# Two-layer hybrid trunk on 8 cores: load order, gates on output tiles, and layers joined without a barrier

## The diff under test

Seven edits. (1) SyncE loads all of x without waiting; GpSimd issues the two ada_w parts after the scaling of groups 1 and 2. (2) In layer 0, transposes are evicted unmodulated and rescaled in place by ScalarE (even blocks) and VectorE (odd blocks). (3) The four `later` products leave the convolution stage, and all 16 follow in the second half. (4) The load that brings a convolution block back is issued by ScalarE. (5) Output weights load straight to bfloat16, and the gate multiplies each output tile on VectorE before the addition to x. (6) Layer 1's transposes are products with the identity that write every fourth column in float32; evictions read contiguously and are shared by ScalarE and VectorE. (7) The barrier goes: layer 1's buffers are laid out anew, and the last group's transposes run inside layer 1's first steps.

```diff
         for tt in range(NT):
-            if tt in (4, 8):
-                e.wait_ge(ada_in[tt // 4 - 1], 64)
             e.dma_start(out=xs[:, tt, :], in_=x_c[rem(tt)]).then_inc(xy_moved[tt], 16)
...
-            if co >= 0 and j == 3:            # SyncE
-                for k in range(4):
-                    e.wait_ge(c_out[k], 16 * (co + 1))
-                e.dma_start(out=cTb[:, co, :]..., in_=c_d[co]...)
...
+        def rows_back(cc):                    # ScalarE
+            for j in range(4):
+                e.wait_ge(c_out[j], 16 * (cc + 1))
+            e.dma_start(out=cTb[:, cc, :]..., in_=c_d[cc]...).then_inc(sem["c_moved"], 16)
...
+                if m >= 6 and m % 4 == 2:
+                    rows_back(m // 4 - 1)
...
-        modulation()
-        transposes(0, 0, xn0[0])
+        for tg in range(4):
+            transposes(0, tg, xn0[tg % 2])
+        for part in range(2):
+            modulation(part)
...
-                    mm = e.transpose(out=bankb[pb][:, j * 128:(j + 1) * 128], ...)
+                    if l == 0:
+                        mm = e.transpose(out=bankb[pb][:, j * 128:(j + 1) * 128], in_=src, identity=ident)
+                    else:
+                        mm = e.matmul(banks[pb][:, j:512:4], lhsT=src, rhs=ident, start=True, stop=True, ...)
...
-            if n in LATER_AT:
-                later(LATER_AT[n], 4 + (n - CONV_LAG + 1) % 2)
...
-            if 4 <= n - LATER_Z + 4 < len(LATER):
-                later(n - LATER_Z + 4, 6 + (n - LATER_Z) % 2)
+            if 0 <= n - LATER_Z < len(LATER):     # LATER_Z 7 -> 2
+                later(n - LATER_Z, 6 + n % 2)
             t4, k = divmod(n - TURN_LAG, 8)
-            if t4 >= 0 and k < 4:
+            if 0 <= t4 < 3 and k < 4:
                 transposes(1, t4, xn1, (2 * k, 2 * k + 1))
...
-        e.drain().then_inc(sem["end_l0"], 1)   # on four engines
-        e.wait_ge(sem["end_l0"], 4)
...
         for t in range(STEPS):
             if item_at(t):
                 project(t)
+            if 0 <= t - LAST_TURN < 4:            # LAST_TURN = 4
+                transposes(1, 3, xn1, (2 * (t - LAST_TURN), 2 * (t - LAST_TURN) + 1))
...
-            e.activation(out=hT[:, c, tg * 512:(tg + 1) * 512].rearrange("p (i j) -> p j i", j=4),
-                         in_=bankb[6 + c % 2][:, 0:512].rearrange("p (j i) -> p j i", j=4), ...)
+            e.activation(out=hT[:, c, tg * 512:(tg + 1) * 512], in_=banks[6 + c % 2][:, :], ...)
...
         for n in range(TAIL):                 # VectorE
+            m = n - OUT_LAG
             if n < 32:
                 normalised(n)
             if 1 <= n < 33:
                 gate_product(n - 1)
-            if 0 <= n - OUT_LAG < 32:
-                residual(n - OUT_LAG)
+            if n < 32:
+                normalised_sum(n)
+            if 0 <= m < 32:
+                gated_out(m)
+                residual(m)
...
+        def gated_out(n):
+            e.wait_ge(sem["out_mm"], n + 1)
+            ...
+            e.tensor_tensor(out=og0[:, :], in0=banks[4 + n % 2][:, :],
+                            in1=gate_rep[:, 0, half * 512:(half + 1) * 512], op=ALU.mult).then_inc(sem["og"], 1)
...
         load_w(0)                             # GpSimd
         for tg in range(4):
             norm_scale(0, tg, xn0[tg % 2])
-            if tg == 1:
-                load_w(1)
+            if 1 <= tg < 3:
+                load_ada(tg - 1)
+        load_w(1)
...
-        for kc in (1, 3, 4, 5, 6, 7):
-            e.wait_ge(wo0_in[kc % 4], 16 * (kc // 4 + 1))
-            e.tensor_tensor(out=wog0[:, kc, :], in0=stg0[kc % 4], in1=gate_rep[:, 0, :], op=ALU.mult)
+        for kc in range(8):
+            e.dma_start(out=wo0s[:, kc, :], in_=wo0_d[kc * 128:(kc + 1) * 128, :]).then_inc(sem["wo0_in"], 16)
```

More of the change, by code:

```diff
@@ L86 @@
 Z_AHEAD, OUT_LAG, TURN_LAG = 6, 9, 22
-TAIL = TURN_LAG + 8 * 3 + 4
+TAIL = TURN_LAG + 8 * 2 + 5
+LAST_TURN = 4
 LATER = [(0, 2, j) for j in range(4)] + [(1, part, j) for part in range(3) for j in range(4)]
-LATER_AT = {2 * k + 6: k for k in range(4)}
-LATER_Z = 7
+LATER_Z = 2
 GATES_BEFORE = [0]
@@ L262, in build @@
     S2 = ar.alloc([S], F32)
-    t1 = [ar.alloc([512], F32) for _ in range(2)]
+    t1 = ar.alloc([512], F32)
+    og0 = ar.alloc([512], F32)
     t2 = [ar.alloc([512], F32) for _ in range(2)]
@@ L266, in build @@
     szt = [ar.alloc([512], BF16) for _ in range(4)]
-    wog0 = ar.alloc([8, D], BF16)
+    wo0s = ar.alloc([8, D], BF16)
     ar.reset()
-    uT = ar.alloc([S], BF16)
     q0 = [ar.alloc([S], BF16) for _ in range(2)]
     k0 = ar.alloc([S], BF16)
+    VT = ar.alloc([S], BF16)
+    sqt = [ar.alloc([512], BF16) for _ in range(2)]
+    sdt = [ar.alloc([512], F32) for _ in range(2)]
     qr = {(g, h): ar.alloc([NREG, 512], BF16) for g in (1, 2) for h in range(2)}
     kr = {g: ar.alloc([NREG, 512], BF16) for g in (1, 2)}
+    w1sl = w1sl + [ar.alloc([8, 128], BF16) for _ in range(4)]
+    assert ar.off <= mark0
+    ar.reset(mark0)
+    P0 = [ar.alloc([31 * 128], BF16) for _ in range(2)]
+    uT = ar.alloc([S], BF16)
     Vt = [ar.alloc([16, 192], BF16) for _ in range(3)]
     Em = [top_em0, ar.alloc([6, 256], BF16)]
-    w1sl = w1sl + [ar.alloc([8, 128], BF16) for _ in range(6)]
+    w1sl = w1sl + [ar.alloc([8, 128], BF16) for _ in range(2)]
     sz1 = gate_rep[:, 0, :].bitcast(BF16)
-    sqt = [ar.alloc([512], BF16) for _ in range(2)]
-    sdt = [ar.alloc([512], F32) for _ in range(2)]
-    P0 = [ar.alloc([31 * 128], BF16) for _ in range(2)]
     PT = [ar.alloc([512], BF16) for _ in range(4)]
@@ L286, in build @@
     ot = ar.alloc([512], F32)
-    VT = ar.alloc([S], BF16)
-    wog1 = [w1sl[i].rearrange("p a b -> p (a b)") for i in (0, 1, 2, 3, 4, 5, 6, 7)]
-    stg1 = [q0[0].bitcast(F32), k0.bitcast(F32)]
+    wo1s = [w1sl[i].rearrange("p a b -> p (a b)") for i in (0, 1, 2, 3, 4, 5, 6, 7)]
+    og1 = [ot, rd]
     def sp_program(e):
@@ L389, in columns, with modulation @@
             return mm
[L391 to L399, removed]
+        def modulation(part):
+            e.wait_ge(ada_in[part], 64)
+            if part == 0:
+                e.wait_ge(sem["sc2h"], 1)
+            take(part, "modT", part + 1)
+            for j in range(4):
+                mm = columns(adaslot[part][j], part, 4 * j)
+            mm.then_inc(sem["mod_mm"], 1)
         def later(k, b):
@@ L495, in out_tile0 @@
             if n == 0:
-                e.wait_ge(sem["wog_pool"], 6)
-                e.wait_ge(sem["wog_dve"], 2)
+                e.wait_ge(sem["wo0_in"], 128)
             pb = 4 + n % 2
-            take(pb, "x_add", n + 1)
+            take(pb, "og", n + 1)
             for kc in range(8):
                 mm = e.matmul(banks[pb][:, :], lhsT=cTb[:, kc, tt * 128:(tt + 1) * 128],
-                              rhs=wog0[:, kc, (n % 2) * 512:(n % 2 + 1) * 512], start=(kc == 0), stop=(kc == 7))
+                              rhs=wo0s[:, kc, (n % 2) * 512:(n % 2 + 1) * 512], start=(kc == 0), stop=(kc == 7))
             mm.then_inc(sem["out_mm"], 1)
@@ L647, in pe_program @@
                 pb = 4 + n % 4
-                take(pb, "x_add", 32 + n + 1)
+                take(pb, "og", 32 + n + 1)
                 for kc in range(8):
@@ L651, in pe_program @@
                     mm = e.matmul(banks[pb][:, :], lhsT=src[:, 512 * (tt // 4) + tt % 4:512 * (tt // 4 + 1):4],
-                                  rhs=wog1[kc][:, half * 512:(half + 1) * 512], start=(kc == 0), stop=(kc == 7))
+                                  rhs=wo1s[kc][:, half * 512:(half + 1) * 512], start=(kc == 0), stop=(kc == 7))
                 mm.then_inc(sem["out_mm"], 1)
@@ L691, in act_program, with hT_scale @@
         e.activation(out=sc2[:, :, 1], in_=cT[:, :], func=AF.Silu).then_inc(sem["silu_c"], 1)
-        norm_stats(0, xn0[0])
-        norm_stats(1, xn0[1])
+        for tg in range(4):
+            norm_stats(tg, xn0[tg % 2])
+        def hT_scale(tg):
+            if tg == 0:
+                e.wait_ge(sem["modA"], 1)
+            for c in range(0, 8, 2):
+                dst = hT[:, c, tg * 512:(tg + 1) * 512]
+                e.wait_ge(sem["hT_raw"], 8 * tg + c + 1)
+                e.activation(out=dst, in_=dst, func=AF.Identity,
+                             scale=modA[:, 0, c:c + 1], bias=modT[:, 0, c:c + 1]).then_inc(sem["hT_act"], 1)
+        def rows_back(cc):
+            for j in range(4):
+                e.wait_ge(c_out[j], 16 * (cc + 1))
+            e.dma_start(out=cTb[:, cc, :].rearrange("p (q i) -> p q i", q=16),
+                        in_=c_d[cc].rearrange("(q a) g i -> (a g) q i", a=8)).then_inc(sem["c_moved"], 16)
+        hT_scale(0)
         e.wait_ge(sem["vecs_in"], 16)
         for n in range(32 + CONV_LAG):
+            if n < 3:
+                hT_scale(n + 1)
             if n < 32:
@@ L744, in act_program @@
             t4, k = divmod(n - TURN_LAG, 8)
-            if t4 >= 0 and k < 4:
+            if 0 <= t4 < 3 and k < 4:
                 hT_evict(t4, 2 * k)
```

(94 more changed lines are left out.)

102 lines of the change are left out of this document (34 added, 68 removed).

## The program it belongs to

```python
for layer in range(2):                       # x: (8, 2048, 1024), one sequence per core
    shift, scale, gate = split(silu(c) @ ada_w[layer] + ada_b[layer], 3)
    h = rms_norm(x, norm_g[layer]) * (1.0 + scale) + shift
    if layer == 0:                           # Conformer convolution
        val, glu_gate, z = split(h @ a_w_in, 3)
        u = causal_depthwise_conv31(val * sigmoid(glu_gate)) + conv_b
        u = silu(layer_norm(u, ln_g, ln_b))
        y = (u * silu(z)) @ a_w_out
    else:                                    # three dilated attention groups, 16 heads of 64
        q, k, v (3 groups), z = h @ b_w_in
        o = merge of causal windows (128,1), (512,4), (2048,16), QK-norm, ALiBi
        y = (o * silu(z)) @ b_w_out
    x = x + gate * y                         # gate: one value per column of y
```

## The kernel as it stood

| | before |
|---|---|
| median of 3 runs, us | 1375.12 |
| profiled execution, us | 1366.09 |
| its span on the slowest core, us | 1364.4 |
| TensorE matmuls, busy us (share) | 1149.9 (84%) |
| VectorE, busy us (share) | 776.0 (57%) |
| ScalarE, busy us (share) | 823.4 (60%) |
| GpSimd, busy us (share) | 184.6 (14%) |
| mean granted TensorE clock, slowest core | 0.956 |

### One profiled run, no edit

The page is one execution under the profiler, slowest core; times in us unless marked ns, Lnnn a source line. Parts: engine busy times, 40 slices in busy tenths (PEclk is TensorE's granted clock), DMA queues, the critical chain, the costliest instruction groups (busy, mean ns, idle before and its releaser), DMA issues.

```text
span 1364.4 us, 27215 instructions; the slowest of 8 cores (1346.2 to 1364.4 us)
## 1 busy us (share of the span) xinstructions
PE 1149.9 (84%) x8866; PEld 674.5 (49%) x9024; DVE 776.0 (57%) x1272; ACT 823.4 (60%) x1340; POOL 184.6 (14%) x190
## 2 busy tenths in 40 slices
PE   0578779728987699999998999999999999998788
PEld 0335445404443246556556556556556556556444
DVE  1345546456764245665665666656656756757633
ACT  2331122304488667877877877877877877787500
POOL 2232323240311200000000000000000000004100
PEclk9989899968998799999999999999999999999789
DMA  9946766564700310220220220220221221203323
GB/s 177 251 99 134 154 146 140 123 185 81 120 1 0 59 30 11 48 51 10 47 52 10 47 51 13 44 51 16 42 51 17 40 51 17 40 9 109 124 93 154
DMA packets 73445, 98.97 MB, mean 73 GB/s; under 512 B 38336, under 2 KB 47328, under 8 KB 73312
## 3 DMA queue, kind: packets, MB, share of 16 engines
q0 software_dynamic: 19728, 44.67, 20.1%
q1 hardware_dynamic: 53584, 52.57, 13.1%
HBM read 121.42 MB, written 20.46 MB: 104 GB/s over the span
## 4 chain that ended last, share of the span: by engine, by line
PE 62%; DMA 12%; ACT 11%; issue 9%; DVE 4%; SPq 1%; POOL 1%; ACTq 0%; DVEq 0%; POOLq 0%
PE bank L574 27%; DMA conv_in<-arena 7%; PE bank L561 6%; PE bank L602 5%; PE bank L651 4%; PE bank L541 4%; PE bank L625 4%; DMA arena<-ada_w 4%; PE bank L449 3%; PE bank L487 3%; PE bank L501 2%; PE bank L620 2%; ACT arena L758 2%; ACT arena L768 2%; ACT hT L685 1%
## 5 line engine op out<-in xcount | busy, mean ns | idle before, releaser
L574 PE MATMUL bank<-hT,arena 128*128 128x512 bf16 x1946 | 486.9, 382 | 5.5 <-ACT hT L685 0.8
L574 PEld LDWEIGHTS bank<-hT,arena 128*128 128x128 bf16 x2048 | 200.6, 100 | 184.5 <-issue 4.3
L789 ACT ACTIVATE arena<-bank 128x512 bf16<-128x512 f32 (+1 forms) x320 | 179.6, 561 | 31.0 <-PE bank L602 30.7
L758 ACT ACTIVATE arena<-bank,epsb 128x512 f32<-128x512 f32 x192 | 131.9, 687 | 109.8 <-PE bank L541 105.0
L1038 DVE SCALAR_TENSOR_TENSOR arena<-bank,gq,arena 128x512 bf16<-128x512 f32 x96 | 84.8, 883 | 159.9 <-ACT arena L761 159.9
L561 PE MATMUL bank<-arena,hT 128*128 128x128 bf16 x2048 | 135.2, 219 | 6.1 <-issue 5.5
L602 PE MATMUL bank<-arena 128*128 128x256 bf16 (+1 forms) x768 | 119.4, 251 | 22.2 <-ACT arena L789 22.0
L761 ACT ACTIVATE arena<-arena 128x512 f32<-128x512 f32 x192 | 121.1, 631 | 18.1 <-ACT arena L758 0.7
L449 PE MATMUL bank<-hT,arena 128*128 128x512 bf16 x503 | 123.4, 401 | 7.2 <-DVE hT L884 6.2
L561 PEld LDWEIGHTS bank<-arena,hT 128*128 128x128 bf16 x2048 | 125.2, 106 | 8.0
L768 ACT ACTIVATE arena<-bank 128x512 bf16<-128x512 f32 x192 | 112.8, 588 | 22.0 <-PE bank L574 20.6
(11 more groups left out here) (98 smaller groups left out, 1418.0 us busy)
## 6 DMA issues: line engine op xcount, KB each, us to landing
arena<-w POOLq DMA_DIRECT2D x80, 256.0 KB, 4.5
arena<-ada_w POOLq DMA_DIRECT2D x24, 512.0 KB, 6.4
xs<-x SPq DMA_DIRECT2D x16, 512.0 KB, 13.3
arena<-wo SPq DMA_DIRECT2D x16, 512.0 KB, 4.3
y<-xs SPq DMA_DIRECT2D x16, 512.0 KB, 2.6
arena<-w POOLq DMA_DIRECT2D x8, 512.0 KB, 6.5
conv_in<-arena SPq DMA_DIRECT2D x32, 128.0 KB, 4.5
arena<-conv_in SPq DMA_DIRECT2D x32, 128.0 KB, 2.7
```

What stands on the lines that cost most here:

```text
L574: mm = e.matmul(banks[b][:, :], lhsT=w[:, dc, :], rhs=hT[:, dc, r * 512:(r + 1) * 512], start=(dc == 0), stop=(dc == 7))
L758: e.activation(out=sdt[n % 2][:, :], in_=banks[4][:, :], func=AF.Ln, scale=1.0 / 64, bias=epsb[:, 0:1]).then_inc(sem["ln_q"], 1)
L789: e.activation(out=dst, in_=banks[5][:, 0:tot], func=AF.Exp).then_inc(sem["pexp"], 1)
```

## A guess before measuring

Layer 0 was taken as bound by waits more than by TensorE; gains 14 + 15 + 9 + 13 + 14 - 1 = 64 us from about 1372 gave 1308, taken as 1313 us because chained gains rarely add fully, range 1288 to 1343.

## Timing with the edit

New time over old: 1.0066, so slower.

The changed kernel takes 1378.13 us (median, 1372.95 to 1489.48), the kernel before in the same comparison 1370.99 us: a ratio of 1.0066, 95% interval 1.005 to 1.0083. It is slower by 0.7%, where 4% faster was forecast. Four of the 40 executions (1433 us and more) fell in a slower state, at a lower granted clock, and the ratio leaves them out.

What follows compares the result with a forecast made beforehand.

Steps and rivals of the forecast that it cites:

- layer 0's second half: Layer 0 after the convolution: gain 9 from the staged weight's wait, plus net 12 to 14 from evictions less gate products.
- the front: Kernel start through four projection tiles: loads, modulation and rescaling, then tiles without DMA gaps, to about 84 us; gain 14.
- the convolution: Layer 0's convolution, 110 to 235 us: return load to ScalarE's queue, four ada_w products leave; gain 15 of 19 idle us.
- 22 us of gate products, of which I charge 8 to the path: Layer 0's second half: VectorE gets 32 gate products of about 0.69 us, 22 us, only 8 lengthening the path.
- The evictions' part of that term: Layer 0's second half: ScalarE's strided 1465 ns evictions become contiguous, perhaps 700 ns each, and are split with VectorE.
- strongest way to the other side: VectorE's added products and evictions set a longer step in layer 0's second half, front gains nothing: 1385 us; slower, chance 0.03.
- 13 MB, an estimated 60 us: Front: x tiles, two ada_w parts and first weights are 13 MB, loaded in an estimated 60 us.
- the staged output weight: Start of layer 0's second half: the 8.52 us wait for staged wo0 goes, with GpSimd's gating products; gain 9.
- The join: Between layers: the wait of some 16 us from last output tile to layer 1's first product hides among projections; gain 14.
- The end: Kernel's end: pays about 1 us for the split gate and addition.

## Looking back

### Why the prediction was wrong

The forecast was 1313 us, from gains of 64 us; the kernel became 0.7% slower (1378.13 against 1370.99 us).

**The main cause** is the order of VectorE's and ScalarE's turns in layer 0's second half, around the new gate product. Between the first normalising operation and the last output tile the kernel after takes 189.2 us on its slowest core, the kernel before 151.1: 38 us lost, where the forecast had a gain of 12 to 14. Of the 74 us between the sum of 64 gained and the 10 lost in the traces, this makes 51, the front 15 and the convolution 10. With two reorderings alone, every product kept (the transpose bank emptied ahead of the output tile on VectorE, the z tile's SiLU ahead of the other on ScalarE), the kernel takes 0.9887 of the time before (0.9853 to 0.9922), against 1.0066: about 1.8% of 1371, some 24 us (26 in the traces), lay in nothing but order. The rest of the 51 are a gain from the evictions that never came and a wait for ada_w, both below.

**The step that failed** is "22 us of gate products, of which I charge 8 to the path". It priced an operation by its length. Put alone into the kernel before, the products cost 13.5 us of this half (9.6 to output tile 21, 3.9 after) and a ratio of 1.0081. What counts is the loop an operation lies in:

- *Up to output tile 21.* Before, a step took 4.0 us, most of it TensorE's own tiles. The product lengthens a loop through VectorE's normalising, two SiLUs and the z tile to 9.1 us for two steps: 96.8 us instead of 84.2. The z tile's SiLU put first, all else kept, gives 88.3.
- *From tile 21,* when the z tiles are done. Half the evictions moved to VectorE, behind an addition that waits for the output tile, while TensorE's next transposes wait for that eviction. TensorE stands 2.0 us for each, and on the slowest core it works at a lower clock there (0.75 granted), so that an output tile takes 3.4 us instead of 1.9: 6.4 us a tile, 46.9 us for the stretch instead of 29.3. Half of the turns on all cores are at the upper level and take 4.85 us; the stretch is 40.2 to 47.2 us on the eight cores, before 28.7 to 29.4. With the eviction ahead of the output tile it is 31.1 us on the slowest core, and the ratio 0.9937 (0.9912 to 0.9961).

**The evictions' part of that term**, the 20 to 22 us that leave a net gain of 12 to 14 beside the 8 charged, is seen in no run. An eviction fell from 1465 ns to 768 on ScalarE and 805 on VectorE, but even with both reorderings output tiles 0 to 31 take 117.3 us, before 113.4. The chain of the kernel before holds 12 us of evictions between these two tiles; they left it, and other waits stand in their place. What the new evictions are worth alone was not tried.

The prediction named the right danger, VectorE's fixed turn setting a longer step, as its strongest way to the other side, and gave slower by over 2% only 0.03. It spoke of load, 22 us of products. VectorE was never full: 72.69 of 96 us busy in the first stretch, 21.90 of 48 in the second. Leaving the gate product out wins 2.1 points (0.9855), which looks like load; but on the slowest cores two fifths of that come from one loop that shortens from 9.1 to 8.2 us (9.7 us in all) and three fifths from the other, which shortens by one product and runs at the upper clock (14.4 us), and the reorderings win almost as much with every product kept.

The Trainium skill (TensorE: Matmul & The Clock Gate, "HAM oscillation — how this bites in real kernels") describes a loop in which TensorE waits for transfers between short bursts and each burst starts at the lower clock. The second loop agrees in part: its waits of 2.0 us are for VectorE, half of its turns have an output tile at 3.4 us (0.75 granted on the slowest core), and the other half keep the upper level, 1.93 us, with waits as long.

**The front gained nothing** where 14 us were forecast: the fifth projection tile's sigmoid starts at 98.1 us, before at 97.4. I took the 97.4 us for the fourth tile's; in the traces the fourth starts at 93.98 before and at 94.64 after, where 84 was forecast. The term that failed is "13 MB, an estimated 60 us", and in it the bytes. The rate held: 217 GB/s over the first 70 us, 218 before. But the transfers issued in the first 75 us add up to 15.3 MB, since the second block of weights (0.5 MB), the gate biases (1.0), the convolution's taps (0.4) and small tables (0.2) come in too, and 15.3 MB at 218 GB/s are 70 us. The last ada_w block lands at 71.2 us, and the modulation waits for it. The rest held: 23.4 us from there to the fourth sigmoid, 24 in the forecast. (Within the 70 us the counted rate falls from 259 to 168 GB/s once x is in and mostly ada_w is left, which is read as float32 and written as bfloat16; the mean is the same as with the two mixed.)

**The convolution gained 4.7 us** where 15 were forecast. I read the slowest transfers of the chain as SyncE's wait for four stores. SyncE's own waits in 97 to 266 us of the kernel before are

```profile
SPq L320 <- DMA conv_in<-arena: 87.9, 28, 7.9
...
SPq L325 <- DMA conv_out<-arena: 4.1, 5, 1.8
```

in total, times, longest. The moved wait (L325) was 4.1 us; the wait for u's own store ahead of its return load (L320) stays, at 99.1 us after. A row of the chain names the transfer, not the reason. How the 4.7 us divide between the moved load and the ada_w products that left was not tried.

**Two terms held.** From the convolution's end to the first normalising operation 7.9 us went with the staged output weight, against 9. The join gained 13.2 us against 14: 3.0 us lie between the last output tile and layer 1's first product, 16.1 before. The end, +0.5, was given 1.

**One cost was missed.** The four ada_w blocks taken out of the convolution meet the others, and from the first normalising operation to output tile 0 it takes 45.5 us instead of 37.7, with ada_w waits of 6.0, 10.8 and 6.2 us in the chain, before one of 5.0. With the products three steps later (and both reorderings) this stretch takes 37.0 to 41.2 us on the eight cores, against 42.3 to 45.9 with the reorderings alone, so most of that cost is the early start. The ratio was 0.9917 all the same, because output tiles 0 to 21 took 6.9 us more: one addition of VectorE there lasted 5.25 us instead of 0.69, beside four operations of GpSimd. What the later start is worth without that meeting is open.

### What to carry to other kernels

Before an operation is added to an engine's fixed order, follow both sides of its wait: which engines need something that stands behind it in the turn, and what it waits for that they make. An engine's busy share, 46 to 76% here, doesn't show such a loop, while the chain of waits shows it, as a pattern that goes round the engines with a fixed period; an operation that waits for another engine belongs behind all that this engine is waiting for. A chain that is one engine alone (3.9 us a step here) may hide a loop hardly shorter: with the product alone put in, two steps of the same order took 8.7 us instead of 7.9. Where a price is bytes over a rate, count every transfer that shares the queues in that time: 15.3 MB here, not 13.

### What the runs showed of the hardware that was not expected

- TensorE's clock took either level in one loop of one kernel. In the changed kernel's second loop TensorE waits 2.0 to 2.1 us for VectorE in each turn; 16 of 32 turns take 4.85 us with an output tile at 1.93 us, the upper level, and 16 take 6.1 to 6.5 us with one at about 3.4 us, the lower. Without the gate product (waits of 1.2 us) all 32 turns take 4.0 to 4.2 us, at the upper level. So 0.8 us less work in a turn won 0.9 us where the clock was up already, and up to 2.5 us where it was down. What chooses the level was not found.
- A VectorE addition of 128x512 float32 with both inputs in SBUF takes 0.69 us alone and 2.64 us beside GpSimd's gating products of the kernel before (L1199, mean 2599 ns). The kernel before, timeline:

```profile
292.06 2.64 DVE L974 TENSOR_TENSOR arena<-arena 128x512 f32<-128x512 f32 x1
294.63 2.83 DVE L970 TENSOR_TENSOR arena<-arena 128x512 f32<-128x512 bf16 x1
```

The Trainium skill (SBUF — State Buffer, "🔬 SBUF: two separate sides") says that the two engines lock a shared port pair for a whole instruction, where VectorE has two SBUF inputs and GpSimd reads SBUF, and that the one that starts first gets it; these rows agree with it. The change took GpSimd's products away, and the same operations take 0.7 us after it. Either engine can be the one that waits: with the ada_w products three steps later, four scalings of GpSimd (L1177) take 4.40 us and VectorE's addition beside them 5.25; later in the same kernel (431.99 us) four such scalings take 5.85 us, and the additions beside them 0.69 to 0.94.
